# Summing the key numbers of a product-key router: one fold on GpSimd and a reduction on VectorE in place of four folds on GpSimd

**Trace summary.** How to read it: one execution, slowest core, us unless ns; L and a number is a source line. 1 busy time by engine, 2 the same in 40 slices (tenths; PEclk the granted TensorE clock), 3 DMA queues, 4 the chain that set the end, 5 groups by cost and what they waited for, 6 DMA issues and landing times.

```text
span 3465.9 us, 50186 instructions
## 1 busy us (share of the span) xinstructions
PE 3142.6 (91%) x15686; PEld 2594.0 (75%) x15686; DVE 2929.8 (85%) x5421; ACT 1051.3 (30%) x1587; POOL 1947.3 (56%) x1460
## 2 busy tenths in 40 slices
PE   6988999398999999999998597298999999999997
PEld 3555555277999999999997264277999999999996
DVE  1655278897999999999998678896999999999998
ACT  2122111143333333333333210143333333333332
POOL 0000024585777777767763024585777877776773
PEclk9999999699999999999999798699999999999999
DMA  5121154058999999999996010148999999999995
GB/s 201 49 100 74 73 186 179 24 218 346 409 409 399 404 404 394 409 404 400 404 406 264 24 49 0 49 212 348 407 410 409 403 404 395 410 400 406 395 398 216
DMA packets 244633, 995.72 MB, mean 287 GB/s; under 512 B 22608, under 2 KB 72528, under 8 KB 204880
## 3 DMA queue, kind: packets, MB, share of 16 engines
q0 software_dynamic: 147456, 536.94, 39.2%
q1 hardware_dynamic: 97104, 457.82, 33.6%
HBM read 941.45 MB, written 53.22 MB: 287 GB/s over the span
## 4 chain that ended last, share of the span: by engine, by line
PE 82%; DVE 10%; issue 3%; DMA 3%; POOL 1%; ACT 1%; DVEq 0%; SPq 0%; POOLq 0%; ACTq 0%
PE bankA L1128 10%; PE bankA L1126 10%; PE bankA L1127 10%; PE bankA L1218 7%; PE bankD L1139 7%; PE bankD L1140 7%; PE bankD L1138 7%; PE bankD L1114 5%; PE bankA L1140 3%; PE bankA L1139 3%; PE bankA L1138 3%; PE bankD L1264 2%; PE bankA L1210 1%; PE bankD L1255 1%; DMA rows<-in_u,idxc 1%
## 5 line engine op out<-in xcount | busy, mean ns | idle before, releaser
L519 POOL DMA_INDIRECT rows<-in_u,idxc x512 | 760.3, 1485 | 230.7 <-issue 134.0
L519 POOL DMA_INDIRECT rows<-in_v,idxc x512 | 673.0, 1314 | 248.2 <-issue 132.9
L1126 PE MATMUL bankA<-hh,uh 128*128 128x384 f32 x2048 | 690.2, 337 | 22.4 <-ACT htok L589 13.8
L1128 PE MATMUL bankA<-hh,ul 128*128 128x384 f32 x2048 | 690.0, 337 | 0.0
L1127 PE MATMUL bankA<-hl,uh 128*128 128x384 f32 x2048 | 688.6, 336 | 0.0
L986 DVE SCALAR_TENSOR_TENSOR acc<-rows,a,acc 128x1024 f32<-128x1024 f32 x512 | 634.0, 1278 | 5.9 <-DMA rows<-in_v,idxc 5.4
L977 DVE CUSTOM_DVE_ANT_0 rows<-rows,htok 128x1024 f32<-128x1024 f32 x512 | 606.6, 1218 | 18.8 <-DMA rows<-in_u,idxc 17.9
L471 POOL TENSOR_TENSOR mask<-mask,topf 128x1280 f32<-128x1280 f32 x32 | 92.0, 2895 | 819.3 <-DVE mask L905 819.3
L573 ACT ACTIVATE wt<-bankA 128x384 f32<-128x384 f32 x256 | 126.0, 492 | 1182.0 <-PE bankA L1128 908.5
L1126 PEld LDWEIGHTS bankA<-hh,uh 128*128 128x128 f32 x2048 | 386.7, 189 | 34.3 <-ACT htok L589 14.5
L1139 PE MATMUL bankD<-vl,wh 128*128 128x512 f32 x1024 | 400.1, 391 | 0.0
(11 more groups left out here) (180 smaller groups left out, 4539.8 us busy)
## 6 DMA issues: line engine op xcount, KB each, us to landing
uraw<-in_uT SPq DMA_DIRECT2D x128, 1024.0 KB
vraw<-in_vP SPq DMA_DIRECT2D x128, 1024.0 KB
gates_scratch<-gbuf SPq DMA_DIRECT2D x12, 4096.0 KB, 11.6
gp<-gates_scratch SPq DMA_DIRECT2D x64, 768.0 KB
sq<-in_ada SPq DMA_DIRECT2D x14, 2048.0 KB, 8.0
wch<-in_ada SPq DMA_DIRECT2D x10, 2048.0 KB, 8.0
wch<-in_wq SPq DMA_DIRECT2D x8, 2048.0 KB, 8.2
rows<-in_u,idxc POOLq DMA_INDIRECT x512
```

Source lines behind the costliest of these rows:

```text
L519: pool.indirect_dma_start(out=rows[:, j, :], out_offset=None, in_=table.rearrange("l e d -> (l e) d"), in_offset=bass.IndirectOffsetOnAxis ...
L1126: pe.matmul(abank[c], hi, hh[:, k, :], start=k == 0, stop=False)
L1128: last = pe.matmul(abank[c], lo, hh[:, k, :], start=False, stop=k == K - 1)
```

**Timings so far.**

- time, median of 3 runs: 3467.66 us (3466.83 to 3468.26)
- profiled execution, its own time: 3467.66 us
- span of the profile: 3465.9 us
- granted PE clock, mean: 0.957
- busy: PE, DVE, ACT, POOL: 91%, 85%, 30%, 56%
- chain that ended last: PE 82%, DVE 10%, issue 3%, DMA 3%, POOL 1%
- POOL L471 (the multiplications): x32, 2895 ns each, 92.0 us busy

**Reference program.**

```python
q = (x @ wq).reshape(t, PEER_HEADS, 2, PEER_HALF)
sc = jnp.einsum('thpc,hpnc->thpn', q, keys).astype(jnp.float32)
s_top, i_top = lax.top_k(sc, PEER_TOPK)                       # 16 of 128, twice
cand = (s_top[:, :, 0, :, None] + s_top[:, :, 1, None, :]).reshape(t, PEER_HEADS, PEER_TOPK * PEER_TOPK)
cs, ci = lax.top_k(cand, PEER_TOPK)                           # 16 of the pairs
i1 = jnp.take_along_axis(i_top[:, :, 0], ci // PEER_TOPK, axis=-1)
i2 = jnp.take_along_axis(i_top[:, :, 1], ci % PEER_TOPK, axis=-1)
idx = i1 * PEER_N_KEYS + i2
g = jax.nn.softmax(cs, axis=-1).astype(h.dtype)
...
a = jnp.einsum('thkd,td->thk', u[ii], xi)
act = jax.nn.gelu(a, approximate=False) * gi
return jnp.einsum('thk,thkd->td', act, v[ii])
```

**Patch.** POOL does one fold only: in each half the entries 8 to 15 are added to the entries 0 to 7 in place (two additions of 128 x 640), and that ends its work on a head. The remaining eight entries are summed by DVE, with one `tensor_reduce` for each half, straight into `i12`. DVE does this for head h-1 inside head h, behind the building of the candidates and ahead of writing `topf`; for the last head it does it behind the loop, ahead of the softmax of the gates. The waits of DVE for `mask_scaled` and for `mask_done` inside a head fall away, as its wait in `key_numbers` now stands before both writes. PE and SP no longer wait for `mask_done`: `routed` comes behind the last `key_numbers`.

```diff
--- before.py
+++ after.py
@@ -292,8 +292,6 @@
         sc_copied = sem("sc_copied")
         mask_ready = sem("mask_ready")
         mask_scaled = sem("mask_scaled")
-        mask_folded = sem("mask_folded")
-        mask_halved = sem("mask_halved")
         mask_done = sem("mask_done")
         sc_used = sem("sc_used")
         gexp_in = sem("gexp_in")
@@ -443,7 +441,6 @@
                     if L == 0:
                         load_later(8, len(ADA_LATER))
                     sp.wait_ge(routed, L + 1)
-                    sp.wait_ge(mask_done, PH * (L + 1))
                     load_u(L, 0, 0)
                     load_u(L, 1, 1)
                     store_gates(L)
@@ -474,19 +471,9 @@
                     last.then_inc(mask_scaled, 1)
                     pool.wait_ge(mask_scaled, h + (L * PH + 1))
                     pool.sem_inc(pool_passed, 1)
-                    m3 = mask[:, :, :, :, :].rearrange("p c t k a -> p (c t k) a")
-                    pool.tensor_tensor(m3[:, :, 0:8], m3[:, :, 0:8], m3[:, :, 8:16], ALU.add).then_inc(mask_folded, 1)
-                    pool.wait_ge(mask_folded, h * 2 + (L * PH * 2 + 1))
-                    pool.sem_inc(pool_passed, 1)
-                    pool.tensor_tensor(m3[:, :, 0:4], m3[:, :, 0:4], m3[:, :, 4:8], ALU.add).then_inc(mask_folded, 1)
-                    pool.wait_ge(mask_folded, h * 2 + (L * PH * 2 + 2))
-                    pool.sem_inc(pool_passed, 1)
-                    pool.tensor_tensor(m3[:, :, 0:2], m3[:, :, 0:2], m3[:, :, 2:4], ALU.add).then_inc(mask_halved, 1)
-                    pool.wait_ge(mask_halved, h + (L * PH + 1))
-                    pool.sem_inc(pool_passed, 1)
                     for c in range(2):
-                        last = pool.tensor_tensor(i12[:, :, c, bass.ds(h * TOPK, TOPK)],
-                                                  mask[:, c, :, :, 0], mask[:, c, :, :, 1], ALU.add)
+                        last = pool.tensor_tensor(mask[:, c, :, :, 0:TOPK // 2], mask[:, c, :, :, 0:TOPK // 2],
+                                                  mask[:, c, :, :, TOPK // 2:TOPK], ALU.add)
                     last.then_inc(mask_done, 1)
 
                 with pool.Fori(1, DT + 1) as i:
@@ -830,6 +817,16 @@
                 if L == 0:
                     v.wait_ge(out_done, 32)
 
+                def key_numbers(h):
+
+                    v.wait_ge(mask_done, h + (L * PH + 1))
+                    v.sem_inc(dve_passed, 1)
+                    for c in range(2):
+                        last = v.tensor_reduce(i12[:, :, c, bass.ds(h * TOPK, TOPK) if not isinstance(h, int)
+                                                   else slice(h * TOPK, (h + 1) * TOPK)],
+                                               mask[:, c, :, :, 0:TOPK // 2], AX.X, ALU.add)
+                    return last
+
                 def head(h, first=False):
                     done = [0]
 
@@ -866,10 +863,9 @@
                                                top[:, 0, :, i0:i0 + ni].unsqueeze(3).to_broadcast([P, TILES, ni, w]),
                                                top[:, 1, :, 0:w].unsqueeze(2).to_broadcast([P, TILES, ni, w]), ALU.add)
                         o += ni * w
+                    if not first:
+                        last = key_numbers(h - 1)
                     then_h(last)
-                    if not first:
-                        v.wait_ge(mask_scaled, h + L * PH)
-                        v.sem_inc(dve_passed, 1)
                     v.tensor_copy(topf[:, 1, :, :], topi[:, 1, :, :])
                     v.tensor_copy(topf[:, 0, :, 0:1], topi[:, 0, :, 0:1])
                     v.tensor_tensor(topf[:, 0, :, 1:TOPK], topi[:, 0, :, 1:TOPK], topi[:, 0, :, 0:TOPK - 1], ALU.subtract)
@@ -895,9 +891,6 @@
                     v.tensor_copy(gt[:, :, 0:TOPK] if first else gt[:, :, bass.ds(h * TOPK, TOPK)], csv[:, :, :])
                     then_h(v.tensor_tensor(pick[:, 1, :], low4[:, :], pick[:, 0, :], ALU.logical_shift_right))
                     then_h(v.tensor_tensor(pick[:, 2, :], ci, pick[:, 1, :], ALU.bitwise_and))
-                    if not first:
-                        v.wait_ge(mask_done, h + L * PH)
-                        v.sem_inc(dve_passed, 1)
                     v.tensor_tensor(mask[:, 0, :, :, :].rearrange("p t k a -> p (t k) a"),
                                     pickf[:, 0, :].unsqueeze(2).to_broadcast([P, n, TOPK]),
                                     first_of.unsqueeze(1).to_broadcast([P, n, TOPK]), ALU.is_ge)
@@ -916,6 +909,7 @@
                 with v.Fori(1, PH) as h:
                     head(h)
                 steps[0] += per_head * PH
+                then(key_numbers(PH - 1))
 
 
                 g3 = gt[:, :, :].rearrange("p t (h k) -> p (t h) k", k=TOPK)
@@ -928,7 +922,6 @@
                 v.tensor_tensor(g3, g3, gsum[:, :].unsqueeze(2).to_broadcast([P, TILES * PH, TOPK]), ALU.mult
                                 ).then_inc(routed, 1)
                 v.wait_ge(routed, L + 1)
-                v.wait_ge(mask_done, (L + 1) * PH)
 
                 by_tile = lambda x: x[:, :].rearrange("p (s t) -> p t s", t=GT)
                 v.tensor_copy(by_tile(gate), gt[:, DT:TILES, :])
@@ -1095,7 +1088,6 @@
             def gates(L):
 
                 pe.wait_ge(routed, L + 1)
-                pe.wait_ge(mask_done, PH * (L + 1))
                 pe.wait_ge(sc_copied, HP * (L + 1))
                 for i in range(1, DT + 1):
                     t = i - 1
```

**Outcome.** New time over old: 1.0061, so slower.

| | before | after |
|---|---|---|
| time, median of 6 runs | 3467.94 us (3466.75 to 3469.46) | 3489.26 us (3485.68 to 3492.78) |
| span of the profiled execution | 3465.9 us | 3484.7 us (its own time 3486.53) |
| POOL busy, instructions | 1947.3 us, 1460 | 1897.1 us, 1412 |
| DVE busy, instructions | 2929.8 us, 5421 | 2939.8 us, 5453 |

The ratio is 1.0061, with a 95% interval of 1.0048 to 1.0075: the changed kernel is 21.3 us slower (16.6 to 26.0). POOL was busy 50 us less, 45 of it in the routing, and DVE 10 us more, and the time went up. DVE's 10 us are a balance: 32 reductions of 0.81 us came in, and three operations of the softmax, which now run when POOL is done, take 5.7 us less per layer.

What follows compares the result with a forecast made beforehand. DVE was taken to pace layer 1's routing loop and to overtake the projections in layer 0's; 11 + 6 + 6 (layer 1's loop, layer 0's loop, tails) = +23 us gave 3490 us, 3482 to 3497 in 8 cases of 10.

Steps and rivals of the forecast that it cites:

- POOL's work taken out of the loop is worth nothing: Layer 1's routing loop: POOL idles until DVE's next masks, so removing two folds and two small additions gains nothing.
- Layer 1's loop, forecast +11 us: Layer 1's routing loop: DVE alone sets the pace; seven heads each pay about 1.6 us for two reductions.
- taken as near free: DVE's loop in layer 1: two waits go, called near-free, with no gain counted.
- Layer 0's loop, forecast +6: Layer 0's routing loop: DVE at 26.1 us overtakes projections at 25.43; five heads at +0.65, two at +1.6.
- The tail, forecast +3 per layer: After each layer's last masks: POOL's 9 us, then reductions and whole softmax in series, near 16 us against 13.
- its 9 us for POOL: Tail of each layer: POOL's 5.7 us of scaling and two additions of about 1.52, where it took 13.
- The sum, forecast +23: Whole kernel: 11 for layer 1's loop, 6 for layer 0's, 6 for the tails; later stages only shift.
- The way to end not slower: Routing: cheap reductions over eight fit layer 0's slack, softmax returns the tail; about 3472 us, within 0.2%; the same 0.04.
- the softmax alone would give something back: Tails, within the not-slower case: the softmax, rid of POOL beside it, gives the tail's loss back.

Runs made afterwards that it cites:

- the second comparison of the same kernel: The changed kernel run again with no edit, against the kernel before on one chip: 3486.84 us, ratio 1.0045 (1.0031 to 1.0059).
- the loop part alone: Changed kernel with its last head as in the kernel before (four POOL folds beside the softmax, `mask_done` waits back): 3482.21 us, ratio 1.0035.
- the tail part alone: Changed kernel with heads 0 to 6 as in the kernel before (four POOL folds), only the last head changed: 3473.82 us, ratio 1.0013.

**Why the time rose, and where the prediction's sum was off.**

**The main cause.** The changed kernel is slower because the loop over heads is paced by DVE, and the change moves work onto DVE. Two reductions over 640 elements lengthen a head of layer 1 from 24.51 to 25.67 us; with only this part of the change the kernel took 3482.2 us against 3469.3, and the two loops were 11.6 us longer in its trace. With only the last head's part (reductions ahead of the softmax) it was 4.5 us slower by time, and its two tails were 3.1 us longer by trace. Together they are the 14.7 us that the routing of the changed kernel takes more, in both of its traces. That is most of the measured 21.3 us; for the rest see the sum, below.

**POOL's work taken out of the loop is worth nothing: right.** POOL lost a quarter of its work there (11.5 us a head to 8.8) and its wait for DVE's masks grew from 12.3 to 16.7 us. With two of the folds given back to it and the reductions cut to two entries, its wait was 13.3 us and a head took 24.66 us.

**Layer 1's loop, forecast +11 us: right in kind, too large.** It was +8.0. The forecast was seven heads at 1.6 us, the price of a pair of reductions; 1.15 us a head came. The pair costs 1.37, as the second overlaps the first and part of the wait for the candidate sums is hidden behind them; and the two waits that the change removes, taken as near free, gave back 0.11 us each (with them put back a head took 25.90 us).

**Layer 0's loop, forecast +6: too large for the same reason.** It was +3.6. The projections on PE pace five of its heads, and DVE was to overtake them, which it did. The slack of 0.92 us that DVE has behind the projections there (24.51 against 25.43) swallows most of 1.15 for five heads, and two heads pay in full: 5 x 0.24 + 2 x 1.15 = 3.5.

**The tail, forecast +3 per layer: +1.6.** The order of events was right, the softmax was priced wrongly. Its subtraction and its normalisation, each over 640 elements, were taken at 1.35 and 1.33 us, about what the second of them took beside POOL. With POOL done they took 0.83 and 0.82, and the copy of 40 elements 0.19 where 0.3 was taken. The forecast's own items also add up to 15.4 us and no more (15.7 with its 9 us for POOL), where it wrote 16; measured were 14.64 against 13.06. Whoever prices an operation that moves out of another engine's shadow has to take the duration that it has alone.

**The sum, forecast +23 against a measured +21.3: right within its range, and not by its terms.** The forecast's terms are all of the routing and make 23, where the routing shows 14.7. That the time came within 2 us of the forecast is luck: the terms were 8 us too large together, and some 7 us that no term held came from elsewhere. In the profiled execution, 18.9 us longer than the one before, 4.1 us lie in code that the change leaves alone. Part of it is the clock of TensorE ahead of the routing, by the windows view, 36 to 51 us from the start; first before, then after:

```profile
36.00:51.00 15.00, 12.33 (x50) 6.59 (x51) 0.37 (x2) 7.25 (x13) 0.00 (x0) 0.77 0.75 286
```

```profile
36.00:51.00 15.00, 12.37 (x42) 7.00 (x43) 0.37 (x2) 6.91 (x12) 0.00 (x0) 0.54 0.73 285
```

The last three columns are the granted clock, the DMA share and GB/s. The clock is the mean over time at its two levels, 2.4 and 1.2 GHz. With 0.54 of it and not 0.77 the same groups of matmuls took longer, by the chain of waits, before and then after:

```profile
37.68 3.21 PE bankA L1194 x16
40.89 2.24 PE bankA L1203 x16
44.11 10.58 PE bankA L1210 x32
```

```profile
37.64 3.64 PE bankA L1186 x16
41.28 3.52 PE bankA L1195 x16
45.78 11.16 PE bankA L1202 x32
```

The last of them ended at 54.69 us before and at 56.94 after, and 2.0 us of that are left at the first masks. The other part is in layer 0's dense experts, where DVE waits for gathered rows. This is the view of DVE's waits from 1400 to 1900 us, after:

```profile
DVE acc L979 <- DMA rows<-in_v,idxc: 13.6, 11, 3.9
```

The trace of before has no such wait in that stretch. Neither part is shown to come from the change: over seven traces of kernels whose code there is the same, the front (all that stands ahead of the first masks) came out 0.6 to 4.1 us later than in the one trace of before, and the stretch from the gates of layer 0 to the routing of layer 1 between -1.6 and +6.6 us. The 6.6 belongs to the kernel with the last reductions behind the softmax, in the slowest of its eleven executions. All seven fronts are later than the one of before, of which there is a single trace, so it may be that trace that was early. The kernel before itself ranged over 9 us, 3466.4 to 3475.3, in 21 runs.

What stays open is how much of the 21.3 us these parts make. The first comparison's interval begins at 16.6 us, above 14.7; the second comparison of the same kernel gave +17.5 by medians, 10.8 to 20.5 by its interval. The variants fit the routing alone: with the loop part alone, with the tail part alone, with the last reductions behind the softmax and with reductions of two entries the medians rose by 12.9, 4.5, 8.9 and 6.9 us, where the traces give the routing 11.4, 3.2, 9.0 and 7.7. A small lasting cost of the changed kernel outside the routing is not excluded: its granted clock, as a mean over an execution, was 0.951 to 0.955 in twelve executions, and that of the kernel before 0.953 to 0.958 in the 21. What that is worth in time no run here shows.

**The way to end not slower, that reductions over groups of eight are far cheaper: fell** (0.81 us for one, where a reduction over as many elements took 0.82 in the trace of before). That the softmax alone would give something back was right in kind: of 6 us forecast for the tails, 3 came.

**What to carry to other kernels.**

Before work is moved between engines, look at who waits for whom: an engine whose wait in the loop is half the loop's length gains nothing by being relieved, and each microsecond put on the engine that it waits for is paid once per round, less any slack that another pacer leaves. A reduction on the pacing engine is paid by the elements that it reads: folding from 16 entries to 2 beside it and reducing the last 2 cost 0.15 us a head here, folding to 8 cost 1.15. Yet the kernel with the deeper folds was still 6.9 us slower than the one before, and by its trace 6.2 us lie in its two tails. Behind the last round the order counts as much as the amount: the same two reductions set behind the softmax and not ahead of it were worth 2.9 us per layer.

**What the runs showed of the hardware.**

The same DVE instruction took up to fifteen times as long beside POOL. In the trace of before the start of the softmax stood beside POOL's multiplications (timeline of DVE, then of POOL):

```profile
2206.13 2.81 DVE L922 COPY gsum<-gt 128x40 f32<-128x40 f32 x1 [0.30 <-DVE mask L905]
2208.97 3.43 DVE L923 TENSOR_TENSOR gt<-gt,gsum 128x640 f32<-128x640 f32 x1
```

```profile
2211.90 3.25 POOL L478 TENSOR_TENSOR mask<-mask 128x1280 f32<-128x1280 f32 x1 [0.18 <-POOL mask L471]
```

Alone these two took 0.19 and 0.83 us. The copy ended at 2208.94, when the first of POOL's two multiplications (2206.01, 2.9 us each) was over, and the subtraction ended 0.7 us behind the second. POOL's next fold, 2.85 to 2.89 us inside the loop, took 3.25 as the subtraction ended beside it. The reduction over 640 elements took 0.82 us beside POOL and 0.82 alone. The Trainium skill, page "SBUF — State Buffer", section "Who interferes with whom", has it so: DVE and GpSimd share a pair of SBUF ports, and whichever takes it first keeps the other out for the whole instruction. On DVE it is taken by an instruction with two inputs in SBUF, against a GpSimd instruction that reads SBUF, and by one in a two-port mode, which a copy can enter; `tensor_reduce` on trn2 never takes part. These traces agree: the copy took 2.81 us beside POOL and the subtraction 3.43, the reduction the same 0.82 as alone. The page "VectorE: DVE Perf Modes", section "The perf-mode tier table (the rule you actually need)", has only the plain mode for `tensor_reduce`. These runs agree: a reduction cost 1.03 ns more for each element read (a pair took 1.54 us over 2 x 640 elements and 0.55 over 2 x 160), no less than a two-input instruction of the changed kernel, with 0.83 us over 640 elements and 1.49 over 1280.

A wait of DVE that had been met long before cost 0.11 us each time, with the semaphore increment behind it: with two of them put back into each head a head took 25.90 us and not 25.67.
